# Early scatter products ahead of a branch, weight splits in halves among features, and cross attention's queries ahead of the next splits, in a two-stack transformer kernel

## What was changed

It changes four places, and nothing of what is computed.

1. `scatter` takes a function `between`: the 12 early products for c = 0 and 1 are issued ahead of the overflow branch. If the overflow block runs, it makes them again at its end.
2. ACT's and DVE's `splits` are taken apart into `split_half`, one half each; `take_features` and `low_parts` take ranges.
3. In cross attention ACT takes memory and queries before it splits tile s + 2, brings the table of the exponential in ahead of that, and splits the halves of s + 2 on both sides of the attention; the table of the square root is brought in within the attention (t == 2). DVE makes the low parts of tile s + 2 after the attention. Tile s + 3 moves to the FFN's start, between features 3 and 4.
4. At the end of FFN 0 the split of the second tile of od_in moves among the feature units: the first half between units 7 and 8, the second between 10 and 11. `add_rows(1)` stands between units 5 and 6 of DVE rather than behind 7.

```diff
@@ PE: scatter and its call @@
-            def scatter(m, l, high, taken, sources):
+            def scatter(m, l, high, taken, sources, between=lambda again: None):
...
                 early, late = sources[:-1], sources[-1:]
+                def open_first():
+                    for c in range(2):
+                        add_part(c, early, opens=True)
                 if early:
                     eng.wait_ge(m["y_taken"], taken - 1)
-                    for c in range(2):
-                        add_part(c, early, opens=True)
+                    open_first()
+                between(open_first)
                 eng.wait_ge(m["y_high"], high)
                 eng.wait_ge(m["y_taken"], taken)
...
                 eng.wait_ge(xg_split, 10 * l + 10)
-                with eng.If(over == 1):
...
-                scatter(moe, l, PASSES * (l + 1), PASSES * (l + 1) + 1, [(i, i) for i in range(PASSES)])
+                def overflow(again):
+                    with eng.If(over == 1):
...
+                        again()
+                scatter(moe, l, PASSES * (l + 1), PASSES * (l + 1) + 1, [(i, i) for i in range(PASSES)], overflow)
@@ ACT: splits @@
+            def split_half():
+                s, i = at_split[0], halves[0]
+                t = tiles[plan.splits[s]]
+                eng.wait_ge(w_loaded[t["slot"]][i], t["loaded"])
+                if s >= SPLITS and i == 0:
+                    eng.wait_ge(weights_used, tiles[plan.splits[s - SPLITS]]["order"] + 1)
+                eng.activation(half_of(high(s), i, t["size"]), half_of(slot(t["n"]), i, t["size"]), ACT.Copy)\
+                   .then_inc(high_ready, 1)
+                halves[0] = 1 - i
+                at_split[0] += i
@@ ACT: cross and feed_forward @@
-                take_features(KD, lambda k: GM[:, 5 + 3 * l, k:k + 1])
+                take_features(range(KD), lambda k: GM[:, 5 + 3 * l, k:k + 1])
+                warm(ACT.Exp)
                 s = tiles[st[f"caq{l}"][0]]["split"]
-                splits(s + 3)
+                splits(s + 2)
                 take_mem(1 + 2 * l, B[4 + mem_chunk(l) % 4].rearrange("p (a n) -> p a n", a=2))
                 take_chunks(st[f"caq{l}"][1], lambda i: QK[:, i, :])
-                splits(s + 4)
-                attention(Pairs(f"ca{l}"))
-                warm(ACT.Sqrt)
+                split_half()
+                attention(Pairs(f"ca{l}"), between=lambda t: warm(ACT.Sqrt) if t == 2 else None)
+                split_half()
...
-                take_features(KD, lambda k: GM[:, 6 + 3 * l, k:k + 1], 4)
+                take_features(range(0, 4), gain, 4)
+                splits(s + 4)
+                take_features(range(4, KD), gain, 4)
...
+                splits(s + 5)
...
-                    take_state(gain, range(4, 16))
+                    take_state(gain, range(4, 8))
+                    split_half()
+                    take_state(gain, range(8, 11))
+                    split_half()
+                    take_state(gain, range(11, 16))
@@ DVE: cross and feed_forward @@
-                splits(s + 4)
+                splits(s + 2)
                 attention(Pairs(f"ca{l}"))
+                splits(s + 3)
...
-                low_parts(KD, lambda k: GM[:, 6 + 3 * l, k:k + 1], 4)
-                splits(tiles[st[f"caq{l}"][0]]["split"] + 5)
+                low_parts(range(0, 4), gain, 4)
+                splits(s + 4)
+                low_parts(range(4, KD), gain, 4)
+                splits(s + 5)
...
-                    low_state(gain, range(4, 8))
+                    low_state(gain, range(4, 6))
                     add_rows(1, done)
-                    low_state(gain, range(8, 16))
+                    low_state(gain, range(6, 8))
+                    split_half()
+                    low_state(gain, range(8, 11))
+                    split_half()
+                    low_state(gain, range(11, 16))
```

More of the change, by code:

```diff
@@ L1789, in _ @@
             at_split, parts = [0], [0]
+            halves = [0]
+            def split_half():
[8 more added lines that the diff above has]
+                at_split[0] += i
             def splits(end):
                 while at_split[0] < end:
[L1794 to L1802, removed]
+                    split_half()
             def high_features(k, count, taken=None):
@@ L1839, in take_state, with take_features @@
                        .then_inc(features_high, 1)
-            def take_features(count, gain=lambda k: 1.0, first=0):
-                for k in range(count):
+            def take_features(steps, gain=lambda k: 1.0, first=0):
+                for k in steps:
                     features[0] += 1
@@ L2337, in feed_forward @@
             def feed_forward(l):
-                take_features(KD, lambda k: GM[:, 6 + 3 * l, k:k + 1], 4)
+                s, gain = tiles[st[f"caq{l}"][0]]["split"], lambda k: GM[:, 6 + 3 * l, k:k + 1]
+                take_features(range(0, 4), gain, 4)
+                splits(s + 4)
+                take_features(range(4, KD), gain, 4)
                 if l == 0:
                     take_mem(2, PS[:, 2:4, S:2 * S])
-                splits(tiles[st[f"caq{l}"][0]]["split"] + 5)
+                splits(s + 5)
                 base, f0 = tiles[st[f"ffn{l}"]], FFN_STEPS * l
@@ L2418, in _ @@
             differences()
-            take_features(KD, lambda k: AG[:, 2:3])
+            take_features(range(KD), lambda k: AG[:, 2:3])
             norm_project("od_out", 24)
@@ L2446, in low_half, with split_half @@
                     .then_inc(split_ready, 1)
+            halves = [0]
+            def split_half():
+                s, i = at_split[0], halves[0]
+                n = plan.splits[s]
+                eng.wait_ge(high_ready, 2 * s + i + 1)
+                low_half(s, n, i, tiles[n]["size"])
+                halves[0] = 1 - i
+                at_split[0] += i
             def splits(end):
                 while at_split[0] < end:
-                    s = at_split[0]
-                    at_split[0] += 1
-                    n = plan.splits[s]
-                    for i in range(2):
-                        eng.wait_ge(high_ready, 2 * s + i + 1)
-                        low_half(s, n, i, tiles[n]["size"])
+                    split_half()
             def low_features(k, count):
@@ L2570, in _, with low_parts @@
             taken = copied["dve"]
-            def low_parts(count, gain=None, first=0):
-                for k in range(count):
+            def low_parts(steps, gain=None, first=0):
+                for k in steps:
                     parts[0] += 1
@@ L3507, in _ @@
                 ins.then_inc(b1_mixed, 1)
-            low_parts(KD, lambda k: AG[:, 2:3])
+            low_parts(range(KD), lambda k: AG[:, 2:3])
             add_normed_project("od_out", 0)
```

18 lines of the change are left out of this document (10 added, 8 removed).

## The program it belongs to

```python
def grouped_moe(h, router_w, router_b, w_gate, w_up, w_down):
    ...                                   # the best group of four, then the best two experts in it
    for e in range(N_EXPERTS):            # 16
        he = jax.nn.silu(t @ w_gate[e]) * (t @ w_up[e])
        y = y + combine[:, e:e + 1] * (he @ w_down[e])

def memory_cross_attention(h, mem_n, wq, wk, wv, wo):
    q = (h @ wq).reshape(B, T, MEM_HEADS, HEAD_DIM)          # 4 heads of 64
    k = (mem_n @ wk).reshape(B, M, MEM_HEADS, HEAD_DIM)      # 256 memory tokens
    v = (mem_n @ wv).reshape(B, M, MEM_HEADS, HEAD_DIM)
    p = jax.nn.softmax(jnp.einsum('bqhd,bmhd->bhqm', q, k) * HEAD_DIM ** -0.5, axis=-1)
    return jnp.einsum('bhqm,bmhd->bqhd', p, v).reshape(B, T, MEM_W) @ wo

def second_block(...):
    for layer in range(DEPTH):            # 2
        ...                               # y = even_mixer_2 or diff_mixer of rms_norm_2(x, g[0])
        x = x + rms_norm_2(y, g[1])
        y = memory_cross_attention(rms_norm_2(x, g[2]), mem_n, ...)
        x = x + rms_norm_2(y, g[3])
        y = swiglu(rms_norm_2(x, g[4]), ffn_wg[layer], ffn_wu[layer], ffn_wd[layer])   # D_FF = 2816
        x = x + rms_norm_2(y, g[5])
```

## The kernel as it stood

| what | value |
|---|---|
| median of three runs | 1750.7 us |
| the profiled execution's own time | 1750.65 us |
| its span | 1748.9 us |
| PE busy | 1657.4 us, 95% |
| DVE busy | 1278.9 us, 73% |
| ACT busy | 1096.5 us, 63% |
| chain that ended last | PE 75%, DVE 10%, ACT 7%, issue 4%, DMA 3% |
| read from HBM | 411.21 MB, 236 GB/s over the span |

### Its profile

How to read it: one execution, slowest core, us unless ns; L and a number is a source line. 1 busy time by engine, 2 the same in 40 slices (tenths; PEclk the granted TensorE clock), 3 DMA queues, 4 the chain that set the end, 5 groups by cost and what they waited for, 6 DMA issues and landing times.

```text
span 1748.9 us, 24863 instructions
## 1 busy us (share of the span) xinstructions
PE 1657.4 (95%) x8427; PEld 1338.7 (77%) x8427; DVE 1278.9 (73%) x2067; ACT 1096.5 (63%) x1693; POOL 13.1 (1%) x27
## 2 busy tenths in 40 slices
PE   5998999999989999999999898889999898989998
PEld 3775778888878768888888787678888676868886
DVE  3874598988977586989989766676666657666665
ACT  3545488888864464888888675665444647654443
POOL 1000000000000000000000000000000000000000
PEclk8999899999999998999999999999999999989999
DMA  9878489999977563999999663116555551325552
GB/s 357 314 270 331 181 322 322 388 331 347 369 273 257 200 216 122 338 327 383 329 339 379 213 217 145 49 73 217 191 170 199 176 193 49 144 88 183 188 192 72
DMA packets 113345, 413.36 MB, mean 236 GB/s; under 512 B 13024, under 2 KB 13072, under 8 KB 112880
## 3 DMA queue, kind: packets, MB, share of 16 engines
q1 hardware_dynamic: 110208, 400.74, 63.3%
q0 software_dynamic: 1936, 8.59, 1.5%
q10 hardware_dynamic: 1120, 2.99, 0.4%
HBM read 411.21 MB, written 1.05 MB: 236 GB/s over the span
## 4 chain that ended last, share of the span: by engine, by line
PE 75%; DVE 10%; ACT 7%; issue 4%; DMA 3%; DVEq 0%; SPq 0%; ACTq 0%
PE banks L815 16%; PE banks L817 15%; PE banks L816 15%; PE banks L1710 10%; PE banks L1711 5%; DVE weights_low L2445 4%; PE banks L1033 1%; ACT qk_features L2050 1%; PE banks L992 1%; PE banks L832 1%; DMA weight_ring<-in_ada_w 1%; PE banks L845 1%; ACT weights_high L2142 1%; ACT scratch L1988 1%; ACT weights_high L1801 1%
## 5 line engine op out<-in xcount | busy, mean ns | idle before, releaser
L2445 DVE TENSOR_TENSOR weights_low<-weight_ring,weights_high 128x1024 fp32r<-128x1024 f32 (+1 forms) x656 | 770.7, 1218 | 142.6 <-ACT weights_high L1801 81.6
L815 PE MATMUL banks<-weights_high,features_parts 128*128 128x512 f32 (+1 forms) x1488 | 593.0, 399 | 16.0 <-DVE weights_low L2445 7.0
L817 PE MATMUL banks<-weights_high,features_parts 128*128 128x512 f32 (+1 forms) x1488 | 581.0, 390 | 0.0
L816 PE MATMUL banks<-weights_low,features_parts 128*128 128x512 f32 (+1 forms) x1488 | 580.6, 390 | 0.0
L2142 ACT ACTIVATE weights_high<-weight_ring 128x1024 fp32r<-128x1024 f32 x384 | 394.4, 1060 | 81.4 <-PE banks L817 51.4
L815 PEld LDWEIGHTS banks<-weights_high,features_parts 128*128 128x128 f32 x1488 | 281.1, 189 | 84.5 <-issue 12.4
L817 PEld LDWEIGHTS banks<-weights_high,features_parts 128*128 128x128 f32 x1488 | 280.8, 189 | 60.0
L816 PEld LDWEIGHTS banks<-weights_low,features_parts 128*128 128x128 f32 x1488 | 281.2, 189 | 54.7 <-issue 0.7
L1801 ACT ACTIVATE weights_high<-weight_ring 128x1024 fp32r<-128x1024 f32 (+1 forms) x176 | 176.7, 1044 | 122.6 <-PE banks L817 42.5
L1710 PE MATMUL banks<-features_parts,weights_high 128*128 128x512 f32 x704 | 252.7, 402 | 0.8 <-DVE features_parts L2580 0.8
L1711 PE MATMUL banks<-features_parts,weights_low 128*128 128x256 f32 x704 | 198.6, 282 | 0.0
(11 more groups left out here) (418 smaller groups left out, 1607.1 us busy)
## 6 DMA issues: line engine op xcount, KB each, us to landing
weight_ring<-in_exp_w_gate SPq DMA_DIRECT2D x128, 512.0 KB, 5.1
weight_ring<-in_exp_w_up SPq DMA_DIRECT2D x128, 512.0 KB, 5.0
weight_ring<-in_exp_w_down SPq DMA_DIRECT2D x128, 512.0 KB, 5.2
weight_ring<-in_ada_w SPq DMA_DIRECT2D x84, 512.0 KB, 5.5
weight_ring<-in_ffn_wg SPq DMA_DIRECT2D x44, 512.0 KB, 4.1
weight_ring<-in_ffn_wu SPq DMA_DIRECT2D x44, 512.0 KB, 4.5
weight_ring<-in_ffn_wd SPq DMA_DIRECT2D x44, 512.0 KB, 4.1
weight_ring<-in_even_w_in SPq DMA_DIRECT2D x28, 512.0 KB, 5.5
```

What stands on the lines that cost most here:

```text
L815: eng.matmul(dst, lh, rh, start=first, stop=False, **kw)
L816: eng.matmul(dst, lh, rl, start=False, stop=False, **kw)
L817: mm = eng.matmul(dst, ll, rh, start=False, stop=last, **kw)
L2445: V(half_of(low(s), i, size), half_of(slot(n), i, size), half_of(high(s), i, size).bitcast(F32), ALU.subtract)\
```

## Timing with the edit

The kernel now needs 1.4% less time.

The changed kernel takes 1725.87 us (median of four runs, 1722.40 to 1726.51) against 1750.83 before: a ratio of 0.9855, 95% interval 0.9838 to 0.9872, 25 us less. Forecast were 1727 and 23.5 us less. The profiled execution of after took 1726.51 us, its span is 1724.7.

The account below looks back on a forecast made before the run. PE is busy 1657.4 of 1748.9 us, so edits pay only where it idles or runs at the lower clock. Gains 2.8 + 4.4 + 5.2 + 3.8 + 7.5 - 0.2 = 23.5 off 1750.65 give 1727, own range 1723 to 1731, overall 1720 to 1737.

Parts of the forecast that it names:

- Scatter 0: Layer 0's scatter: early products cover most of the jump past the overflow block, 2.8 us gained after a clock loss.
- the lower end: Layer 0's scatter: the jump begins only behind the early products, gaining 1.85 us before the clock loss.
- Scatter 1: Layer 1's scatter: the same jump covered by early products, 4.4 us gained, between 3.5 and 5.2.
- the 3.5 of my sum for that case: Layer 1's scatter: gain of 3.5 us if the late products after the jump run at 1.2 GHz.
- the slower rival: Expert and FFN loops: longer PE program makes loops fetch on every return, up to 1771.7 us; chance 0.03.
- Cross 0 and 1: Cross attention of layers 0 and 1: queries ahead of the split start scores and exponentials earlier, gaining 5.2 and 3.8 us.
- End of FFN 0: End of FFN 0 and od_in: waits for x_state and weights_low shrink and the clock recovers, 7.5 us gained.
- FFN starts: Start of both FFNs: the moved tile split gains nothing and stalls 0 to 0.6 us each, 0.2 lost in all.
- Rival 1, the clock: od_in, scatter 1 and cross 1: shortened waits still bring 1.2 GHz, gain only 18.6, 1732 us; chance 0.20.
- Rival 3, the clock helps more: FFN 1's start (3.0) and late scatter products (1.6 and 0.8) run at 2.4 GHz: 1721.5 us; chance 0.10.
- Rival 5, loads: Earlier stretches meet tiles that have not landed, and all but a few us go: 1748 us; chance 0.02.
- Rivals 2, 4, 6: 2: jump not covered, 1733, 0.10; 4: table load's tail delays queries, 1729.7, 0.05; 6: loops fetch every return, 1771.7, 0.03.

Follow-up runs that it names:

- again_twice: Changed kernel with the never-taken repeat of the early products written twice in layer 0's overflow block, moving layer 1's code 24 instructions: 1729.22 us.
- placed_near: Changed kernel with never-run or long-set semaphore waits placed ahead of layer 0's experts and in the stick-breaking layer, none in the overflow block: 1723.52 us.
- scatter_alone: Kernel before with only the early scatter products added: 1740.02 us, ratio 0.9920 to 0.9953.
- after_again: Changed kernel measured once more with no edit, on another chip: 1725.14 us, ratio 0.9845 to 0.9887.
- no_early_table: Changed kernel without the exponential's table brought in ahead of the queries in both cross attentions: 1727.54 us, ratio 0.9853 to 0.9890.

## Looking back

### Why the prediction was right, point by point

- **Scatter 0**: 2.8 forecast, 2.5 measured, by the mechanism named: the jump is issued with the first early product (506.79 and 506.72), runs 5.03 us beside 3.0 us of products, and 1.2 GHz follows. The branch did not wait for the products' end, so the lower end (1.85 before the clock) was too careful.
- **Scatter 1**: 4.4 forecast, 6.0 measured. This is the step that was wrong in its reason. I took layer 1's jump for the same as layer 0's and costed it at its old length. It became short because the change moved its code, which again_twice undid with instructions that never run and placed_near repeated in layer 0. At its old length, in again_twice, the cover that I forecast is worth 3.3 us to the end of the late products, with 1.2 GHz behind it, near the 3.5 of my sum for that case; the other 2.9 I had not forecast. I looked for such an effect of the code's place in the loops, as a loss (the slower rival), and not in the jump, as a gain.
- **Cross 0 and 1**: 5.2 and 3.8 forecast, 4.9 and 3.5 measured. Scores move as said (2.8). The term that was mis-sized is the start of the first shift. I let it begin after two of the 16 products, 0.55 us behind the first score; it came 1.17 us behind it, and the exponential 1.64 rather than 1.1. The program signals a head only behind its second block of rows (L1063), and the trace has that signal on the seventh of the 16 products, which starts 0.75 us behind the first. The turns of cross 1 then stood 3.17 behind the exponential, as in the earlier trace rows, so the fill products held nothing. Timeline after, cross 0 (table load beside the features, an activation right behind it, scores, shift, exponential) and cross 1 (scores, exponential, turns), the answer to the earlier trace rows:

```profile
1146.36 1.28 ACT L1890 ACT_TABLE_LOAD   x1
...
1147.65 0.20 ACT L1890 ACTIVATE unused_results<-epsilon 128x1 f32<-128x1 f32 x1
...
1149.17 2.00 PE L1060 MATMUL banks<-mem_keys_values,qk_features 64*128 64x256 f32 x16 [0.47 <-ACT qk_features L1870]
1150.34 0.42 DVE L2747 CUSTOM_DVE_ANT_0 scratch<-banks,constants 128x256 f32<-128x256 f32 x1 [3.48 <-PE banks L1060]
...
1150.81 0.51 ACT L2004 ACTIVATE scratch<-scratch,row_shifts 128x256 f32<-128x256 f32 x1 [0.74 <-DVE row_shifts L2747]
...
1506.55 2.00 PE L1060 MATMUL banks<-mem_features,qk_features 64*128 64x256 f32 x16 [0.47 <-ACT qk_features L1870]
...
1508.18 0.51 ACT L2004 ACTIVATE scratch<-scratch,row_shifts 128x256 f32<-128x256 f32 x1 [0.74 <-DVE row_shifts L2747]
...
1511.35 1.18 PE L1076 MATMUL banks<-constants,scratch 128*128 128x128 f32 x8
```

- **End of FFN 0**: 7.5 forecast, 7.8 measured (1.1 and 6.6). The wait for weights_low is gone and od_in ran at 2.4 GHz; the second half's stall was below the 0.25 that I took off. Timeline after, the turn behind x_state and the product that waited 4.12 us in the earlier trace rows, both now without a wait:

```profile
1366.35 0.27 PE L930 MATMUL banks<-constants,x_state 128*128 128x128 f32 x1
...
1374.91 0.39 PE L815 MATMUL banks<-weights_high,features_parts 128*128 128x512 f32 x1
```

- **FFN starts**: 0.2 of loss forecast, nothing seen. Feature 4's low part is part of a group of three that DVE starts at 1176.91, and PE's steps keep their 0.92 us.
- **Rival 1, the clock**: fell at its three places: the first products of od_in, scatter 1 and cross 1 had no 1.2 GHz left; behind scatter 0 it stayed, as the sum had it. But 1.2 GHz appeared at the rotations of od_in, 1.4 us, and FFN 1 got 1.2 us back. The rotations have the same two waits, 1.55 and 1.07 or 1.08 us, in both traces; after them PE went on at 2.4 GHz before the change and at 1.2 after it (the window at 1417.10 above). Of the other twelve traces nine have 1.2 GHz there and three have not, so no part of the change is shown to bring it. The fall of the clock can't be read from the wait ahead of it alone, as I did. The same rotations in a window of the kernel before, with PEclk at 1.00:

```profile
1437.00:1440.41 3.41, 2.78 (x15) 2.41 (x16) 3.13 (x12) 0.39 (x1) 0.00 (x0) 1.00 0.86 297
```

- **Rival 3, the clock helps more**: in part. The start of FFN 1 got back 1.2 of the 3.0, scatter 1's late products ran at 2.4 GHz and scatter 0's did not. Its terms add up to 1721.75, not 1721.5 (23.5 and 5.4 off 1750.65).
- **Rival 5, loads**: right at one place, 3.1 us of scatter 1's gain, about half of it by the clock, but 1.0 in scatter_alone and 0.4 in after_again; I had given it 0.02 because only one wait in the rows was for a DMA. I had not looked at stalls beside the edits that a shift could lengthen.
- **Rivals 2, 4, 6**: fell. Early products neither waited nor pushed the jump behind them; the early table load holds nobody (no_early_table); no fetch on q8 came back in a loop.

In sum the mechanisms held place by place but for scatter 1's jump; that the total came within 1.1 us is luck in part, because misses of both signs met: 23.5 - 0.3 (scatter 0) + 1.6 (scatter 1) - 0.6 (cross attentions) + 0.3 (od_in) + 0.2 (FFN starts) + 1.2 (clock of FFN 1) - 3.1 and - 1.4 (given back) + 2.35 (ahead of every edit) + 0.5 (behind FFN 1's first steps) = 24.2, and the profiled executions differ by 1750.65 - 1726.51 = 24.1. Without the 2.35 it would be 21.8, 1728.9, inside the forecast's own range too.

### What to carry to other kernels

A taken jump is worth its own row: see when it is issued, what runs beside it, and where its target lies; a few instructions that never run made a jump 4 us longer or shorter here. PE's wait behind it changed by 1.3 to 1.7 us, and about as much came on top by the clock, which isn't shown to follow from it. Work that needs nothing from behind a branch belongs ahead of it. When a stage gets shorter, look for the next stall behind it that waits for a load, since it takes its share back, and count gains by the clock only where a trace shows them.

### What the runs showed of the hardware

- A jump took 0.33 to 0.35 us in the table above where its target lay in its own or the next stretch of 256 instructions, and 4.26 to 5.03 where it lay beyond; over all traces 0.33 to 0.50 and 4.26 to 5.43, the long ones with a packet on q8 within. One packet of 16 KB on q8 stands for some 250 PE instructions in straight code. The Trainium skill, "Runtime: NRT & Kernel Launch", section "Instruction fetch mechanics", says this of forward jumps: a taken branch whose target isn't in the current two-page window forces a fetch, pages being 256 instructions. The runs agree, and give the price. They do not agree with it for back edges: loops of 692 instructions returned in 0.2 us with no fetch.
- PE's sequencer was ahead of its array: the jump's record begins 0.07 us behind the start of the first early product (506.79 and 506.72), though the early products' 24 instructions stand ahead of the jump and run for 3.0 us.
- An fp32 matmul that isn't rounded, and isn't a turn, has two products and two weight loads in the trace: 8427 records of each for 7700 that the program runs.
- The exchange of ACT's table takes 1.28 us, and the next activation starts 0.01 us behind it, on the path too: 1150.26 + 1.28 and 1151.55 in no_early_table. The Trainium skill, "ScalarE: Activation LUTs", section "What ACT_TABLE_LOAD costs", gives 2.66 us with a drain; no run here shows the drain.
